# Half of the low part of four in 24 expert weight granules on GpSimd, and the expert loops written out

## The edit

In each group of both layers, granules 5, 11, 17 and 23 of the 24 have their low part split: VectorE computes the first 1024 columns and GpSimd the second 1024, with a semaphore of its own (`pool_low`), for which TensorE and the queue of loads wait as well. GpSimd does the four halves of group 0 first, then, for each later group, the four additions to `x` of the group before and then its four halves. The loops over the groups are written out on all five engines.

```diff
+SHARED = (5, 11, 17, 23)
...
         def split_low(dve, m, loops=0):
             n = N_OF[m]
+            part = slice(0, 1) if shared(m) else slice(0, 2)
             dve.wait_ge(high_ready, loops * MOE_GRAN + m + 1)
-            dve.tensor_tensor(w_low[:, m % SPLIT], ring[:, n % RING], w_high[:, m % SPLIT].bitcast(F32),
+            dve.tensor_tensor(w_low[:, m % SPLIT, part], ring[:, n % RING, part], w_high[:, m % SPLIT, part].bitcast(F32),
                               ALU.subtract).then_inc(low_ready, 1)
+        def wait_low(eng, m, loops=0):
+            eng.wait_ge(low_ready, loops * MOE_GRAN + m + 1)
+            if shared(m):
+                eng.wait_ge(pool_low, loops * len(SHARED) + pool_turn(m))
...
-                with sp.Fori(0, groups) as g:
+                for g in range(groups):
                     for j in range(MOE_GRAN):
-                        sp.wait_ge(low_ready, g * MOE_GRAN + (m0 + j + 1))
+                        wait_low(sp, m0 + j, g)
...
-                        pe.wait_ge(low_ready, g * MOE_GRAN + (m + 1))
+                        wait_low(pe, m, g)
...
-                with pe.Fori(1, GROUPS) as g:
+                for g in range(1, GROUPS):
...
-                with act.Fori(1, GROUPS) as g:
+                for g in range(1, GROUPS):
...
             def add_outputs(layer):
                 base = 4 * (GROUPS - 1) * layer
-                with pool.Fori(0, GROUPS - 1) as g:
+                def half_low(m, loops=0):
+                    pool.wait_ge(high_ready, loops * MOE_GRAN + m + 1)
+                    pool.tensor_tensor(w_low[:, m % SPLIT, 1], ring[:, N_OF[m] % RING, 1], w_high[:, m % SPLIT, 1].bitcast(F32),
+                                       ALU.subtract).then_inc(pool_low, 1)
+                for s in SHARED:
+                    half_low(M_MOE[layer] + s)
+                for g in range(GROUPS - 1):
                     for i in range(4):
                         t, cols = i // 2, slice((i % 2) * 512, (i % 2 + 1) * 512)
                         pool.wait_ge(scatter_term, g * 4 + (base + i + 1))
                         pool.tensor_tensor(x[:, t, cols], x[:, t, cols], term(i), ALU.add).then_inc(x_added, 1)
+                    for s in SHARED:
+                        half_low(M_MOE[layer] + MOE_GRAN + s, g)
...
-                        ins = dve.tensor_scalar(sel[:, t, :], iota, slot_of[:, t, bass.ds(g, 1)], None, ALU.is_equal)
+                        ins = dve.tensor_scalar(sel[:, t, :], iota, slot_of[:, t, g:g + 1], None, ALU.is_equal)
...
-                with dve.Fori(1, GROUPS) as g:
+                for g in range(1, GROUPS):
```

More of the change, by code:

```diff
@@ L107, with shared, pool_turn @@
 assert MOE_GRAN % RING == 0 and MOE_GRAN % SPLIT == 0
+def shared(m):
+    return any(m >= m0 and m < m0 + GROUPS * MOE_GRAN and (m - m0) % MOE_GRAN in SHARED for m0 in M_MOE)
+def pool_turn(m):
+    return sum(shared(i) for i in range(m + 1))
 SH1, SC1, G1, SH2, SC2, G2 = range(6)
@@ L227, in trunk_kernel @@
         high_ready, low_ready = sem("high_ready"), sem("low_ready")
-        w_used = sem("w_used")
+        w_used, pool_low = sem("w_used"), sem("pool_low")
         ada_dve, ada_pool, ada_scaled = sem("ada_dve"), sem("ada_pool"), sem("ada_scaled")
@@ L294, in free_slot @@
                 if kind[0] == "dense":
-                    sp.wait_ge(low_ready, kind[1] + 1)
+                    wait_low(sp, kind[1])
                 else:
```

## The program it belongs to

```python
def _grouped_moe(h, router_w, router_b, w_gate_up, w_down):     # 256 tokens, 16 experts in 4 groups, top 2 inside one group
    ...
    y = jnp.zeros_like(t)
    for e in range(N_EXPERTS):
        gu = t @ w_gate_up[e]                                    # 1024 -> 2 x 512
        hid = jax.nn.silu(gu[:, :D_EXPERT]) * gu[:, D_EXPERT:]
        y = y + gates[:, e:e + 1] * (hid @ w_down[e])            # 512 -> 1024
    return y.reshape(bsz, seq, d)

def reference(...):
    for i in range(DEPTH):                                       # DEPTH = 2
        ...
        x = x + g1 * y                                           # y: the mixer
        h = _rmsnorm(x, norm_g[i, 1]) * (1 + sc2) + sh2
        x = x + g2 * _grouped_moe(h, router_w, router_b, moe_w_gate_up[i], moe_w_down[i])
    return _rmsnorm(x, final_g)
```

## Where the time went without the edit

| | |
|---|---|
| median of 3 runs | 1175.89 us (1174.38, 1175.89, 1178.04) |
| span of the profiled execution | 1175.5 us |
| TensorE busy | 1081.4 us (92%) |
| VectorE busy | 925.0 us (79%) |
| ScalarE busy | 695.5 us (59%) |
| GpSimd busy | 258.2 us (22%) |
| chain that ended last | PE 71%, DVE 12%, issue 8%, ACT 5%, POOL 2%, DMA 1% |

### One profiled run, no edit

The page is one execution under the profiler, slowest core; times in us unless marked ns, Lnnn a source line. Parts: engine busy times, 40 slices in busy tenths (PEclk is TensorE's granted clock), DMA queues, the critical chain, the costliest instruction groups (busy, mean ns, idle before and its releaser), DMA issues.

```text
span 1175.5 us, 14618 instructions
## 1 busy us (share of the span) xinstructions
PE 1081.4 (92%) x5448; PEld 905.2 (77%) x5448; DVE 925.0 (79%) x843; ACT 695.5 (59%) x611; POOL 258.2 (22%) x144
## 2 busy tenths in 40 slices
PE   2899999898999999999969989999799999999995
PEld 2897885776887887878748887988588878788784
DVE  6788575566989989899855687585779898998988
ACT  3644465444767776667645453444467776677665
POOL 0875343210003003030002377442000030300300
PEclk9999999897999999999979999999999999999998
DMA  9857787471988988889845656656449898898981
GB/s 386 350 235 302 309 318 305 177 286 39 374 329 314 360 326 335 324 321 363 313 161 195 272 227 257 259 202 236 179 175 369 316 329 337 322 372 304 338 335 57
DMA packets 46838, 332.21 MB, mean 283 GB/s; under 512 B 5184, under 2 KB 5440, under 8 KB 7104
## 3 DMA queue, kind: packets, MB, share of 16 engines
q1 hardware_dynamic: 46784, 331.48, 73.8%
HBM read 330.41 MB, written 1.05 MB: 282 GB/s over the span
## 4 chain that ended last, share of the span: by engine, by line
PE 71%; DVE 12%; issue 8%; ACT 5%; POOL 2%; DMA 1%; DVEq 0%; SPq 0%; ACTq 0%; POOLq 0%
PE ps L586 22%; PE ps L391 20%; PE ps L608 11%; PE ps L413 8%; DVE w_low L283 3%; PE ps L520 3%; ACT w_high L277 2%; DMA ring<-stream_dram 1%; PE ps L595 1%; PE ps L486 1%; POOL ada_acc L1014 1%; DVE ada_acc L1099 1%; PE ps L370 1%; POOL area L1025 1%; PE ps L538 1%
## 5 line engine op out<-in xcount | busy, mean ns | idle before, releaser
L283 DVE TENSOR_TENSOR w_low<-ring,w_high 128x2048 fp32r<-128x2048 f32 x262 | 623.7, 2396 | 122.3 <-ACT w_high L277 120.2
L277 ACT CAST w_high<-ring 128x2048 fp32r<-128x2048 f32 x262 | 499.5, 1913 | 210.6 <-PE ps L391 67.7
L1014 POOL TENSOR_TENSOR ada_acc<-ada_acc,ring 128x1024 f32<-128x1024 f32 x40 | 113.1, 2829 | 298.5 <-DVE ada_acc L1099 147.3
L586 PE MATMUL ps<-w_high,h_high 128*128 128x512 f32 x512 | 161.1, 396 | 2.3 <-DVE w_low L283 1.6
L586 PE MATMUL ps<-w_low,h_high 128*128 128x512 f32 x512 | 158.2, 390 | 0.0
L586 PE MATMUL ps<-w_high,h_low 128*128 128x512 f32 x512 | 157.9, 390 | 0.0
L1060 POOL TENSOR_TENSOR x<-x,scratch 128x512 f32<-128x512 f32 x12 | 15.4, 1304 | 505.5 <-DVE scratch L1433 505.5
L586 PEld LDWEIGHTS ps<-w_high,h_low 128*128 128x128 f32 x512 | 96.1, 188 | 20.5
L586 PEld LDWEIGHTS ps<-w_low,h_high 128*128 128x128 f32 x512 | 96.1, 188 | 20.4
L586 PEld LDWEIGHTS ps<-w_high,h_high 128*128 128x128 f32 x512 | 93.5, 188 | 22.8 <-DVE w_low L283 2.4
L413 PE MATMUL ps<-h_high,w_high 128*128 128x256 f32 x320 | 91.3, 285 | 3.7 <-ACT area L776 3.7
(11 more groups left out here) (198 smaller groups left out, 1516.6 us busy)
## 6 DMA issues: line engine op xcount, KB each, us to landing
ring<-stream_dram SPq DMA_DIRECT2D x310, 1024.0 KB, 5.7
rows<-gate_bias_dram SPq DMA_DIRECT2D x4, 512.0 KB, 8.7
x<-x_dram SPq DMA_DIRECT2D x1, 1024.0 KB, 7.1
out_dram<-xn SPq DMA_DIRECT2D x2, 512.0 KB, 2.6
area<-decay_dist_dram SPq DMA_DIRECT2D x1, 512.0 KB, 13.4
rows<-final_g_dram SPq DMA_DIRECT2D x1, 512.0 KB, 4.9
const<-const_dram SPq DMA_DIRECT2D x1, 384.0 KB, 12.6
area<-mix_w_dram SPq DMA_DIRECT2D x1, 256.0 KB, 4.2
```

The costliest lines, as they stand in the source:

```text
L277: act.copy(w_high[:, m % SPLIT], ring[:, n % RING]).then_inc(high_ready, 1)
L283: dve.tensor_tensor(w_low[:, m % SPLIT], ring[:, n % RING], w_high[:, m % SPLIT].bitcast(F32), ALU.subtract).then_inc(low_ready, 1)
L586: last = pe.matmul(ps[:, 2 * (e % 2) + h, :], a[:, k, 0:P], w[:, m % SPLIT, kc, h * 512:(h + 1) * 512], start=(k == 0 and i == 0), stop=(k ...
L1014: pool.tensor_tensor(acc, acc, ring[:, ADA_OF[job, kp] % RING, 1, :], ALU.add).then_inc(ada_pool, 1)
```

## Timing with the edit

Change in run time: +3.4%.

The kernel takes 1215.67 us (median of 4 runs, 1215.29 to 1216.33) where it took 1175.86 us on the same chip. The ratio is 1.0341, with a 95% interval of 1.0329 to 1.0353: 3.4% slower, or 39.8 us.

The account below looks back on a forecast made before the run. The prediction took TensorE to bound the expert stages and summed 14 us (granule 5) + 8 us (granule 23) - 3 us (written-out code) = +19 us, giving 1195 us, between 1174 and 1211 us.

Parts of the forecast that it names:

- VectorE's relief is worth only its waits: Expert stages: TensorE's matmuls run almost without a gap, so relieving VectorE wins only TensorE's short waits.
- The six waits for the gate product in the later groups: Start of each later group: first expert's transposes wait 0.95 us for VectorE; about 0.9 us each would go, then be lost.
- Granule 5 is late by 2.3 us net: Each later group: GpSimd's half, queued behind its additions to `x`, ends 2.3 us late, six times, 14 us in all.
- 3.3 us for a half: Time assumed for GpSimd's half of a low part, allowing for GpSimd and VectorE slowing each other.
- Granule 23 is late by 1 us: Each of eight groups: TensorE waits already, and GpSimd's half would start it 1 us later, 8 us in all.
- The written-out code saves 3 us: Loops over groups written out: saves register work on VectorE and ScalarE, which wait little on the path; -3 us.
- The strongest way to the other side: GpSimd's additions shorten, halves end in time, six 0.9 us waits go, code saves 3 us: 1167 us; chance of faster 0.15.

## Afterwards

### Why the prediction was right in direction and too low in size

The kernel became 39.8 us slower (1175.86 to 1215.67 us); 19 us were forecast, and the stated range ended at 1211 us. The main cause of the measured outcome is the half of granule 5 in the six later groups. GpSimd comes to it only behind its four additions to `x`, and TensorE waits 4.07 us for it each time; behind each wait its clock runs at 1.2 instead of 2.4 GHz for about 3.5 us. With granule 5 alone shared the kernel took 1210.98 us, 35.7 us more than before. With granule 5's half put ahead of the additions the waits for GpSimd there vanished.

- **TensorE bounds the expert stages, and VectorE's relief is worth only its waits.** Right. With granules 11 and 17 alone shared the kernel took 1175.89 us against 1176.05 us before: halves in time are worth nothing. The six waits for the gate product in the later groups did go (5.7 us in all) and were lost in the wait behind them, as said; two of 0.9 us came in the first groups, where none was expected. The relief hung on GpSimd's half being late: with that half ahead of the additions VectorE's own half of granule 5 took 3.44 us beside it, where a whole granule takes 2.29 us undisturbed, and the six waits were back.

- **Granule 5 is late by 2.3 us net, six times, 14 us.** The mechanism was right and the size too small. The net is 24.4 us of new waits less the 5.7 us at the gate product, 18.7 us, or 3.1 us each; with the 1.8 us of the first groups it is 20.5 us. The term rested on 3.3 us for a half; it took 4.39 us there. VectorE had begun its low part of the next granule 0.53 us earlier, at 376.35 us, and GpSimd's half ended 2.20 us behind the end of that, about what a half takes alone (2.40 us). The trace before had two additions, of 1024 columns together, in 6.62 us beside VectorE's low parts, so 3.3 us was no upper bound.

- **What the sum left out: the clock.** This is the step that failed most. The prediction counted a wait at its own length and put what follows it at nothing. In the trace the granted clock falls to 0.50 at the end of the 4.07 us wait, and pairs of matmuls start up to 0.99 us apart instead of 0.455 us: 1.4 to 1.7 us behind each wait, about 9.8 us in all. The eight waits of 1.6 us for granule 23 brought no such fall (clock 1.00 from 386 to 461 us, for one, with such a wait in it). The Trainium skill, "TensorE: Matmul & The Clock Gate", section "Why this matters for your kernels", warns of idle gaps between bursts of matmuls because they bring the array back to the lower clock. The trace agrees: each 4.07 us gap of this kernel was followed by the lower clock.

- **Granule 23 is late by 1 us, eight times, 8 us.** Right. Its waits grew from 3.1 to 13.0 us, 9.9 us in all, or 1.2 us each. GpSimd's half took 3.4 us there, near the 3.3 us assumed. When TensorE was let wait for GpSimd's half only ahead of the matmuls that read it, the waits fell to 1.7 us, but the wait for the low part of the output grew by 4.8 us.

- **The written-out code saves 3 us.** Wrong. With the loops written out and nothing on GpSimd the kernel took 1177.91 us, ratio 1.0017 (1.0001 to 1.0033), against 1176.05 us before, and its groups stayed 75.6 us apart: nothing was saved in a group.

- **The strongest way to the other side, every half in time.** It holds for half of the granules only. GpSimd's additions got shorter (their second pair 5.6 instead of 6.6 us), but by 1 us, where granule 5 was 4 us late.

In sum, 20.5 + 9.8 + 9.9 = 40.2 us, and 1.3 us of further waits for VectorE's low parts, stand against 14 + 0 + 8 - 3 = 19 us forecast. They are the growth of the expert stages, 41.1 us; the rest of the kernel was 2.6 us shorter in the profiled execution. No error made up for another: every term came out above its forecast.

How far the place in GpSimd's queue is to blame, and how far contention, came out less simply. With granule 5's half ahead of the additions the kernel took 1201.39 us, 14 us less than the change and not the 34 us that six waits with their slow stretches make up. The additions then ran beside VectorE's selection and its low part of granule 7 and slowed them from 0.47 to 1.97 us and from 2.29 to 3.39 us, and TensorE waited 2.1 us for VectorE in each later group. With the additions behind granule 11 that went too, and 1195.65 us were left. So the place in GpSimd's queue decides who waits and how long. Whether some order with four shared granules costs nothing was not found: every one tried stayed above the kernel before, which puts none of this work on GpSimd, and only granules 11 and 17 alone came out level with it.

### What to carry to other kernels

Before moving work from an engine that is busy but waited for by nobody, look at what the bounding engine waits for: that wait is all there is to win. For each moved piece, take the time at which the helper's queue lets it start and its slowest measured speed, and set its end against the moment at which the bounding engine needs it; where it is late, look also at whether the gap that it makes is long enough to bring TensorE's clock down, and count what is lost behind it.

### What the runs showed of the hardware

GpSimd and VectorE delay each other when both read two operands from SBUF. GpSimd's addition of 512 columns took 1.28 to 1.32 us beside VectorE operations that read PSUM, and 3.31 to 3.36 us beside VectorE's low parts; its 1024-column half took 2.40 to 4.41 us. In the pairs looked at, the one that started first kept its length and the other ended behind it by about the time that it takes alone:

```profile
354.09 1.23 DVE L295 TENSOR_TENSOR w_low<-ring,w_high 128x1024 fp32r<-128x1024 f32 x1
354.14 3.41 POOL L1078 TENSOR_TENSOR w_low<-ring,w_high 128x1024 fp32r<-128x1024 f32 x1 [19.29 <-ACT w_high L288]
```

These are the two halves of granule 23 in the change: VectorE's, first by 0.05 us, takes 1.23 us, and GpSimd's ends 2.23 us behind it. With granule 5's half ahead of the additions GpSimd was first by 0.05 us (373.25 and 373.30 us): it took 2.40 us, and VectorE's half took 3.44 us and ended 1.09 us behind it. In the change VectorE's half of granule 5, beside GpSimd's additions, took 2.31 us, no less than a whole granule (2.29 us) undisturbed. The Trainium skill, "GPSIMD Engine Reference", section "Specifications", says that GpSimd shares its SBUF interfaces with VectorE and lists as contending those VectorE instructions that have two SBUF inputs or run in a two-port mode. The trace agrees on the first with the numbers above.

VectorE's selection, which reads one SBUF tensor and takes 0.47 us for two instructions, took 1.96 us beside GpSimd's half and ended 0.3 us behind it (381.55 and 381.27 us); with the half of granule 5 ahead of the additions it took 1.97 us and ended 0.1 us behind an addition (382.51 and 382.43 us). A very short VectorE operation can thus cost four times its length beside GpSimd.

TensorE's clock fell behind every wait of 4.07 us in the expert stages, six in the change and six with granule 5 alone shared, and behind four of the six waits of 2.5 us where TensorE waited for GpSimd's half only ahead of the matmuls that read it. It fell behind none of the six waits of 2.1 us with granule 5's half ahead of the additions, and behind none of the waits of 1.6 us. It was then down for some 3.5 us, but for nearly twice that behind two waits of the kernel that shares granule 5 alone.
